# Projection tiles in pairs by seven block products, with the weight sums on VectorE

## The diff under test

The last 38 of the 45 tiles are made in 19 pairs. A pair is two tiles f (columns), two halves d of the input features and, of the tokens, two thirds T1 and T2: of these eight block products only seven are made, by Strassen's scheme. The third T3 is made with four plain products. That is eleven blocks for each pair, each of four feature blocks by three matmuls. The token sums and differences are made once, behind the first tiles (GpSimd adds, VectorE joins and writes the low parts, ScalarE the high parts). For every pair VectorE makes five sums of weight blocks (128x512), the eleven low parts (128x512) and four combinations of a bank with a kept tile (128x352); ScalarE makes the eleven high parts and the other outputs, and applies the tanh or scale of two thirds behind the combinations. A block's parts are made two or three blocks ahead in four slots, the sums three or five ahead in two.

Of the order: attention's head 0 (four tiles) is projected behind the recurrence in place of one merge-gate tile, the six tiles of the second recurrence half are all merge gates, and 16 tiles are left in attention. Loads and buffers are placed anew to fit.

```diff
-        "gla1": heads(0)[0:3] + mg(6, 9),
-        "third": mg(9, 10),
-        "att": [("dg", 0)] + heads(1) + mg(10, 11) + heads(2) + mg(11, 12) + heads(3) + mg(12, 16),
+        "gla1": mg(6, 12),
+        "third": heads(0),
+        "att": heads(1) + heads(2) + mg(12, 14) + heads(3) + mg(14, 16),
...
+    def block(p, x):
+
+        n = BLOCKS * p + x
+        for m in range(n + 1, min(n + 6, BLOCKS * PAIRS)):
+            at_ = divmod(m, BLOCKS)
+            if at_[1] in SUMS and m - SUM_AHEAD[at_[1]] == n:
+                stages.append(("sum",) + at_)
+        for m in range(n + 1, min(n + 4, BLOCKS * PAIRS)):
+            at_ = divmod(m, BLOCKS)
+            if m - PART_AHEAD[at_[1]] == n:
+                stages.append(("part",) + at_)
+        if x == 5:
+            stages.append(("rawfree", p))
+        if n == BLOCKS * PAIRS - 1:
+            stages.append(("split", len(tiles)))
+        stages.append(("block", p, x))
+        if later:
+            stages.append(later.pop(0))
+        if x in UNIT_OF:
+            stages.append(("out", p, x))
+        if x >= 9:
+            t = NSTD + 2 * p + x - 9
+            if tiles[t][0] in POSTED:
+                stages.append(("post", t))
+            finished(t)
+        if p == PAIRS - 1 and x in (7, 10):
+            stages.extend(("bsplit", th) for th in (BORDER[0:1] if x == 7 else BORDER[1:]))
...
+        T1, T2, T3 = (slice(TH * n, TH * (n + 1)) for n in range(3))
+
+        def moving(x):
+
+            if x in (0, 7, 8):
+                return ((SUMH, SUML), XD[0], XD[1])[(0, 7, 8).index(x)]
+            d, cols = {1: (0, T3), 2: (1, T3), 3: (0, T3), 4: (1, T3), 5: (0, T1), 6: (1, T2), 9: (1, T1), 10: (0, T2)}[x]
+            return XH[:, KH * d:KH * (d + 1), cols], XL[:, KH * d:KH * (d + 1), cols]
+
+        CONV = [(0, (0, T1), (1, T2), ALU.add), (7, (1, T1), (0, T1), ALU.subtract), (8, (0, T2), (1, T2), ALU.subtract),
+                (9, (1, T1), (1, T2), ALU.add), (10, (0, T1), (0, T2), ALU.add)]
...
+                elif kind == "part":
+                    p, x = st[1], st[2]
+                    n = BLOCKS * p + x
+                    if x in SUMS:
+                        act.wait_ge(s_sum, 5 * p + SUMS[x] + 1)
+                    elif x < 5:
+                        raw_ready(act, pair_tile(p, (x - 1) // 2))
+                    if n >= 4:
+                        act.wait_ge(s_blk, n - 3)
+                    else:
+                        act.wait_ge(s_unit, units_done(NSTD - 2 + n // 2))
+                    nc.scalar.activation(block_parts(p, x)[0], block_source(p, x), ACT.Copy).then_inc(s_phi, 1)
+                elif kind == "out" and st[2] in (0, 2, 4, 7, 8):
+                    p, x = st[1], st[2]
+                    u = pair_unit(p, UNIT_OF[x])
+                    bank = PJ[u % 2][:, 0:TH]
+                    f = 1 if x in (4, 7) else 0
+                    if x in (2, 4):
+                        place_free(pair_tile(p, f))
+                    act.wait_ge(s_blk, BLOCKS * p + x + 1)
+                    act.wait_ge(s_uout, u)
+                    if x == 0:
+                        nc.scalar.activation(TS[:, :], bank, ACT.Copy).then_inc(s_uout, 1)
+                    else:
+                        tile_part(pair_tile(p, f), T1 if x == 7 else T2 if x == 8 else T3, bank)
...
+                elif st[0] == "ca":
+                    c = st[1]
+                    _, (d0, t0), (d1, t1), op = CONV[c]
+                    if c == 0:
+                        pool.wait_ge(s_xl, 2 * KD_)
+                    if c >= 2:
+                        pool.wait_ge(s_cl, c - 1)
+                    if c:
+                        pool.wait_ge(s_cs, c)
+                    for dst, X in ((conv_sum(c), XH), (conv_place(1), XL)):
+                        last = nc.gpsimd.tensor_tensor(dst, X[:, KH * d0:KH * (d0 + 1), t0].bitcast(F),
+                                                       X[:, KH * d1:KH * (d1 + 1), t1].bitcast(F), op)
+                    last.then_inc(s_ca, 1)
...
+                elif kind == "sum":
+                    p, x = st[1], st[2]
+                    n = 5 * p + SUMS[x]
+                    if x == 0:
+                        raw_ready(dve, pair_tile(p, 0))
+                        raw_ready(dve, pair_tile(p, 1))
+                    if n >= 2:
+                        q, y = divmod(n - 2, 5)
+                        dve.wait_ge(s_plo, BLOCKS * q + list(SUMS)[y] + 1)
+                    (f0, d0), (f1, d1), op = {0: ((0, 0), (1, 1), ALU.add), 5: ((1, 0), (1, 1), ALU.add),
+                                              6: ((0, 0), (0, 1), ALU.add), 9: ((0, 1), (1, 1), ALU.subtract),
+                                              10: ((1, 0), (0, 0), ALU.subtract)}[x]
+                    nc.vector.tensor_tensor(block_source(p, x), raw_block(p, f0, d0), raw_block(p, f1, d1), op).then_inc(s_sum, 1)
+                elif kind == "part":
+                    p, x = st[1], st[2]
+                    hi, lo = block_parts(p, x)
+                    dve.wait_ge(s_phi, BLOCKS * p + x + 1)
+                    nc.vector.tensor_tensor(lo, block_source(p, x), hi.bitcast(F), ALU.subtract).then_inc(s_plo, 1)
+                elif kind == "out" and st[2] in (5, 6, 9, 10):
+                    p, x = st[1], st[2]
+                    u = pair_unit(p, UNIT_OF[x])
+                    bank = PJ[u % 2][:, 0:TH]
+                    dve.wait_ge(s_blk, BLOCKS * p + x + 1)
+                    dve.wait_ge(s_uout, u)
+                    if x < 9:
+                        nc.vector.tensor_tensor(TS[:, :], TS[:, :], bank, ALU.subtract).then_inc(s_uout, 1)
+                    else:
+                        nc.vector.tensor_tensor(raw_output(pair_tile(p, x - 9))[:, T1 if x == 9 else T2], bank, TS[:, :],
+                                                ALU.add).then_inc(s_uout, 1)
+                elif kind == "cs":
+                    c = st[1]
+                    dve.wait_ge(s_ca, c + 1)
+                    nc.vector.tensor_tensor(conv_sum(c), conv_sum(c), conv_place(1), ALU.add).then_inc(s_cs, 1)
+                elif kind == "cl":
+                    c = st[1]
+                    hi, lo = moving(CONV[c][0])
+                    dve.wait_ge(s_ch, c + 1)
+                    nc.vector.tensor_tensor(lo[:, :, :], conv_sum(c), hi[:, :, :].bitcast(F), ALU.subtract).then_inc(s_cl, 1)
...
-            def three(out, wh, wl, xh, xl, first, last):
-
-                nc.tensor.matmul(out, wh, xh, start=first, stop=False)
-                nc.tensor.matmul(out, wh, xl, start=False, stop=False)
-                return nc.tensor.matmul(out, wl, xh, start=False, stop=last)
+            def three(out, wh, wl, xh, xl, first, last, more=False):
+
+                nc.tensor.matmul(out, wh, xh, start=first, stop=False, skip_group_check=more)
+                nc.tensor.matmul(out, wh, xl, start=False, stop=False, skip_group_check=more)
+                return nc.tensor.matmul(out, wl, xh, start=False, stop=last, skip_group_check=more)
...
+                elif kind == "block":
+                    p, x = st[1], st[2]
+                    n = BLOCKS * p + x
+                    start = x in (0, 1, 3, 5, 6)
+                    j = UNIT_OF.get(x, UNIT_OF.get(x + 1))
+                    u = pair_unit(p, j)
+                    if x not in (2, 4):
+                        pe.wait_ge(s_uout, u - 1)
+                    if p == 0 and x in (0, 7, 8, 9, 10):
+                        pe.wait_ge(s_cl, (0, 7, 8, 9, 10).index(x) + 1)
+                    pe.wait_ge(s_plo, n + 1)
+                    wh, wl = block_parts(p, x)
+                    xh, xl = moving(x)
+                    for k in range(KH):
+                        last = three(PJ[u % 2][:, 0:TH], wh[:, k, :], wl[:, k, :], xh[:, k, :], xl[:, k, :],
+                                     start and k == 0, x not in (1, 3) and k == KH - 1, x in (7, 8, 9, 10))
+                    last.then_inc(s_blk, 1)
```

More of the change, by code:

```diff
@@ L36 @@
 KC = T + PAST
+NSTD = 7
+KH = KD_ // 2
+BLOCKS = 11
+UNITS = 9
+SUMS = {0: 0, 5: 1, 6: 2, 9: 3, 10: 4}
+UNIT_OF = {0: 0, 2: 1, 4: 2, 5: 3, 6: 4, 7: 5, 8: 6, 9: 7, 10: 8}
+PART_AHEAD = {x: 2 if x < 3 else 3 for x in range(BLOCKS)}
+SUM_AHEAD = {x: 3 if x == 0 else 5 for x in SUMS}
+BORDER = (2, 0, 1)
+ALIGN = 56
 O_DQ, O_DK, O_DV, O_DG = 0, 512, 1024, 1536
@@ L149, in unit @@
             return
+        if kind == "pair":
+            block(i, th)
+            return
         t = at[kind, i]
         if th == 0:
[L152 to L158, removed]
+            if t < NSTD - 1:
+                stages.append(("split", t + 1))
+            else:
+                stages.extend([("rawload", t + 2), ("sum", 0, 0)])
+        if t == NSTD - 1 and th == 2:
+            stages.extend([("part", 0, 0), ("part", 0, 1)])
+        stages.append(("unit", t, th, 0))
         if later:
@@ L162, in unit @@
         if th == 2:
[L163 to L174, removed]
@@ L176, in stage_list, with finished @@
```

(130 more changed lines are left out.)

184 lines of the change are left out of this document (90 added, 94 removed).

## The program it belongs to

```python
def project(x, g_in, w_in, w_alpha_up, b_alpha):
    xn = rmsnorm(x, g_in)
    h = xn @ w_in
    split_points = [int(o) for o in np.cumsum(IN_SIZES)[:-1]]
    dq, dk, dv, dg, gq, gk, gv, gg, ga, mg = jnp.split(h, split_points, axis=-1)
...
        dq, dk, dv, dg, gq, gk, gv, gg, log_a, mg = project(xp, norm_in_g[l], w_in[l], w_alpha_up[l], b_alpha[l])
        oa = diff_attend_prompt(dq, dk, dv, lam)
        s_p, ob = gla_prompt(gq, gk, gv, log_a)
        xp = merge_branches(xp, oa, ob, dg, gg, mg, da_norm_g[l], gla_norm_g[l], lam_init,
                            w_branch_a[l], w_branch_b[l], w_out[l])
```

## Baseline

| what | value |
| --- | --- |
| median time | 928.63 us |
| profiled execution, its time and span | 929.81 us, 928.0 us |
| TensorE busy (matmuls) | 904.6 us, 97% |
| VectorE busy | 475.1 us, 51% |
| ScalarE busy | 362.1 us, 39% |
| GpSimd busy | 116.8 us, 13% |
| chain that ended last | TensorE 92%, VectorE 2%, DMA 2% |
| granted TensorE clock, mean | 0.999 |

### Its profile

The page is one execution under the profiler, slowest core; times in us unless marked ns, Lnnn a source line. Parts: engine busy times, 40 slices in busy tenths (PEclk is TensorE's granted clock), DMA queues, the critical chain, the costliest instruction groups (busy, mean ns, idle before and its releaser), DMA issues.

```text
span 928.0 us, 16661 instructions
## 1 busy us (share of the span) xinstructions
PE 904.6 (97%) x6664; PEld 832.6 (90%) x6664; DVE 475.1 (51%) x1103; ACT 362.1 (39%) x879; POOL 116.8 (13%) x210
## 2 busy tenths in 40 slices
PE   5999999999999999999999999999999999999997
PEld 4799999989999999999899989998998999988885
DVE  6523477741217776244563555445638775751224
ACT  6655344431335444134443344334425333430011
POOL 2001133310102332000000000000000002530000
PEclk9999999999999999999999999999999999999999
DMA  8021013122110213251132201221114235741222
GB/s 280 8 66 46 24 47 94 47 70 78 46 46 24 67 34 96 60 197 29 41 141 75 68 8 47 75 76 47 47 47 147 86 94 162 214 153 45 91 91 79
DMA packets 85903, 74.11 MB, mean 80 GB/s; under 512 B 4730, under 2 KB 78148, under 8 KB 85572
## 3 DMA queue, kind: packets, MB, share of 16 engines
q1 hardware_dynamic: 85828, 73.06, 25.5%
HBM read 53.32 MB, written 19.73 MB: 79 GB/s over the span
## 4 chain that ended last, share of the span: by engine, by line
PE 92%; DVE 2%; DMA 2%; issue 1%; ACT 1%; POOL 1%; SPq 0%; DVEq 0%; POOLq 0%; ACTq 0%
PE proj_bank L1444 20%; PE proj_bank L1446 19%; PE proj_bank L1445 19%; PE turn_bank L1704 4%; PE score_banks L1671 4%; PE score_banks L1444 4%; PE score_banks L1446 4%; PE score_banks L1445 4%; PE turn_bank L1688 2%; DMA w_raw<-in_w_out 2%; PE turn_bank L1560 1%; PE turn_bank L1619 1%; PE score_banks L1604 1%; PE turn_bank L1622 1%; DVE branch_out L1297 1%
## 5 line engine op out<-in xcount | busy, mean ns | idle before, releaser
L1444 PE MATMUL proj_bank<-x_hi,w_hi 128*128 128x352 f32 x1032 | 342.7, 332 | 0.0
L1446 PE MATMUL proj_bank<-x_hi,w_lo 128*128 128x352 f32 x1032 | 331.8, 322 | 0.0
L1445 PE MATMUL proj_bank<-x_lo,w_hi 128*128 128x352 f32 x1032 | 331.2, 321 | 0.0
L1444 PEld LDWEIGHTS proj_bank<-x_hi,w_hi 128*128 128x128 f32 x1032 | 194.1, 188 | 2.2 <-issue 0.4
L1445 PEld LDWEIGHTS proj_bank<-x_lo,w_hi 128*128 128x128 f32 x1032 | 194.5, 188 | 0.0
L1446 PEld LDWEIGHTS proj_bank<-x_hi,w_lo 128*128 128x128 f32 x1032 | 193.8, 188 | 0.0
L635 DVE TENSOR_TENSOR w_lo<-w_raw,w_hi 128x1024 fp32r<-128x1024 f32 x49 | 59.9, 1222 | 64.9 <-ACT w_hi L631 64.9
L1003 ACT ACTIVATE probs<-score_banks,softmax_stats 128x128 f32<-128x128 f32 (+8 forms) x72 | 51.2, 712 | 77.1 <-DVE softmax_stats L1351 61.2
L1058 POOL TENSOR_TENSOR decays<-log_decay 128x128 f32<-128x128 f32 (+1 forms) x122 | 47.2, 420 | 151.2 <-ACT log_decay L940 151.2
L1073 POOL TENSOR_TENSOR stats<-stats,minus_half 128x1 f32<-128x1 f32 (+1 forms) x36 | 19.7, 547 | 366.5 <-DVE stats L1384 366.5
L1348 DVE TENSOR_REDUCE softmax_stats<-score_banks 128x1 f32<-128x128 f32 (+8 forms) x72 | 51.6, 717 | 18.4 <-PE score_banks L1675 18.1
(11 more groups left out here) (196 smaller groups left out, 1424.3 us busy)
## 6 DMA issues: line engine op xcount, KB each, us to landing
w_raw<-in_w_in SPq DMA_DIRECT2D x44, 512.0 KB, 4.1
merge_tanh_scratch<-feature_stage SPq DMA_DIRECT2D x16, 528.0 KB, 3.1
feature_stage<-merge_tanh_scratch SPq DMA_DIRECT2D x10, 528.0 KB, 3.6
x_rows<-in_x_prompt SPq DMA_DIRECT2D x8, 512.0 KB, 6.6
w_raw<-in_w_out SPq DMA_DIRECT2D x8, 512.0 KB, 4.7
branch_out<-in_x_prompt SPq DMA_DIRECT2D x8, 512.0 KB, 3.6
out<-branch_out SPq DMA_DIRECT2D x8, 512.0 KB, 2.6
tokens_stage<-merge_tanh_scratch SPq DMA_DIRECT2D x6, 528.0 KB, 3.6
```

The source lines that it names most:

```text
L1444: nc.tensor.matmul(out, wh, xh, start=first, stop=False)
L1445: nc.tensor.matmul(out, wh, xl, start=False, stop=False)
L1446: return nc.tensor.matmul(out, wl, xh, start=False, stop=last)
```

## Expected

TensorE was taken to bound the kernel, with VectorE becoming the limit beside the recurrence. 892 us from fewer matmuls, plus 26 in the recurrence, 14 in attention and 5 for handovers gave 937 us, range 914 to 960.

## Timing with the edit

The kernel now needs 7.6% more time.

The kernel after takes 999.39 us (median of 4 runs, 996.41 to 1001.83) against 928.68 us (4 runs) before: ratio 1.0758, 95% interval 1.0728 to 1.0789. It is slower by 71 us, outside the forecast range of 914 to 960 us.

A forecast was written before the change was run, and what follows sets the result against it.

The forecast's parts named there:

- The direction: Whole kernel: slower, 937 us, with chances of 0.62 slower, 0.06 within 0.2% and 0.32 faster.
- the work itself: VectorE, all pairs: about 13 us per pair instead of two 1.22 us splits, 10.7 more each, some 200 us in all.
- VectorE's total: Recurrence stretches: VectorE's 93 and 89 us become the limit over TensorE's 75; TensorE loses about 15 and 11 us.
- the look-ahead of three blocks: Recurrence stretches: making parts three blocks ahead hides some 3 us of TensorE's loss to VectorE.
- TensorE's work: TensorE, nineteen pairs: 132 matmuls per pair instead of 144, 228 fewer at 0.159 us, 36 us less.
- Attention: Third stage and attention: VectorE 271 us against TensorE's 315, but near 90% outside head 0's pairs; 14 us lost.
- The other side: Attention absorbs VectorE's work in gaps, the recurrence loses only what totals force: about 917 us; chance of faster 0.32.
- the 892 of TensorE's need: Whole kernel: TensorE's saving of 36 us alone would give about 892 us.

## Looking back

### Why the prediction was wrong

**The cause.** Most of the 71 us by which the kernel became slower come from VectorE beside the recurrence. Each pair of tiles put 13 us of weight sums, low parts and combinations into VectorE's queue, where two splits of 1.2 us had stood, and there VectorE had neither the time nor the right place for them. The two recurrence halves grew from 90 and 92 to 114 us each. With the sums and low parts made an eighth as wide in these six pairs alone, the kernel came back from 999.4 to 971.2 us; with the sums and the high and low parts of each chunk's first block queued ahead of the recurrence's own instructions, and no work changed, to 977.8; with both to 945.6, and the halves to 89 us each. The 28 and 22 us of the two edits add up, to 54 with both. The last edit moves ScalarE's high parts along with VectorE's instructions; which of the two queues counts more is not shown.

**The direction, and the work itself, were right.** The forecast was slower, by some 200 us more of VectorE's work; VectorE's busy time went from 475 to 677 us. The instructions took 0.68 to 0.69 and 0.52 us, near what their like took in the profile before.

**The step that failed: VectorE's total was taken for the length of the halves.** The prediction put 93 and 89 us of VectorE's work beside the recurrence, took this as the time the work would need, and charged 26 us for both halves against a TensorE at its best. By the reckoning of 0.159 us for each matmul taken away, 58 us were lost there. VectorE was busy for 89 us of each half, but the halves took 114. That the 89 agrees with the forecast is partly chance: the prediction's stretches were 81 us long, not the 90 and 92 us of the halves as measured. Over a whole half TensorE needed 84 to 86 us by the reckoning, so VectorE's total forces only 3 to 5 us of the 28 to 30 lost in each. The rest is waiting and the clock: in the first half TensorE was idle for 23.7 us (10.2 for low parts, 9.6 for the recurrence's outputs, 3.2 for ScalarE's outputs, 0.7 for a decayed key), against 1.5 before.

A sum of busy times is a lower bound only. Here VectorE works through the recurrence's instructions of a chunk in one run of 6.6 us, in order, while TensorE had parts for at most three blocks of 1.9 us in hand. When those were used it idled for up to 3.7 us at a time, and VectorE in its turn stood idle for 25 us of each half, 13 of them for TensorE's results and 9 for ScalarE's high parts. The splits before stood a whole tile ahead, 11.4 us of matmuls. The prediction named the look-ahead of three blocks, and used it only as 3 us of relief. That place in the queue counts apart from time is shown by the edit that only moves the parts: over the kernel the waits for low parts went from 22.7 to 2.3 us.

**A term left out: the clock.** The prediction had TensorE's work fall by 36 us. Its busy time fell by 4.7 us. After an idle stretch of 3.25 us in one chunk the granted clock was 0.50, the lower level of 1.2 GHz, from 171.5 to 174.6 us, and matmuls started 0.29 us apart instead of 0.159. The Trainium skill, "TensorE: Matmul & The Clock Gate", section "HAM oscillation — how this bites in real kernels", says of a kernel that waits for transfers between its matmuls that the idle gaps bring TensorE's clock down each time; the trace agrees for this stretch, with another kind of wait. Over the kernel the mean clock was 0.967, against 0.999 before, and 31.5 us of busy time are put down to it: nearly half of the net loss. With thin sums and low parts queued first the clock in both halves was 1.00 again and TensorE needed 82.4 us for the matmuls that had taken 90.6.

**A term left out: the stretch ahead of the recurrence, +12 us.** The conversions of the tokens (their sums and differences, and the high and low parts of these) were counted as nothing. With them left out the kernel took 989.2 us, and the recurrence began at 107.5 us instead of 120.5 (108.5 before).

**Attention, near in size and wrong in cause.** The prediction charged 14 us for VectorE at 90% of the time; 21 us were lost by the reckoning of 0.159 us per matmul. From 490 to 750 us, though, VectorE was busy for 217 of 260 us and TensorE still for 255, at the full clock. 12 us of idle time lie between 750 and 780 us, where the pairs end. Branch B's input, loaded back at 749 us and landed 10 us later, holds ScalarE there for 6.2 us, and through it VectorE and TensorE. Without that wait the kernel took 992.9 us and attention 7.4 us less. 3 of the 21 us belong to the order of the tiles: attention with plain tiles in nearly the same order was 3 us longer than reckoned as well. The rest was not taken apart.

**The other side.** The prediction said that without losses beyond the totals 917 us could come out. With VectorE's part of the blocks nearly gone from the halves (sums and low parts thin and queued first, combinations copied by ScalarE) the kernel still took 943.1 us, 51 above the 892 of TensorE's need. The halves were 4 and 2 us above their need. Elsewhere the conversions cost 10 us, the load 6.5 and the order 3.4 (931.9 us with plain tiles). If these add, about 25 us, most of it in attention and in the stretches between, remain unassigned.

### What to carry to other kernels

When a product is cut into smaller blocks, everything that is prepared "so many blocks ahead" comes nearer in time: compare that look-ahead, in microseconds, with the longest run of other work in the preparing engine's queue, not with the engine's busy share. Where in-order engines feed each other, the sum of the fullest one is a lower bound; here 89 us of VectorE's work made 114. An idle gap of TensorE can cost twice, once for the gap and once for the matmuls at the lower clock behind it: here 71 us of idle time and 31.5 us of slower matmuls.

### What the runs showed of the hardware that was not expected

Some VectorE instructions took about five times as long beside a GpSimd addition. Scaling a tile of 1024 fp32 columns took VectorE 0.74 to 0.75 us in every case before and after but one: the last, of 32 partitions, took 3.68 us in the kernel after, where GpSimd had just begun the first token sum. Behind the first tiles the same happened to q_decayed and decays, which otherwise take 0.68 and 0.69 us. The kernel after:

```profile
30.39 3.68 DVE L1354 TENSOR_SCALAR x_rows<-x_rows,stats 32x1024 f32<-32x1024 f32 x1
...
29.90 3.64 POOL L1298 TENSOR_TENSOR branch_out<-x_hi 128x1408 f32<-128x1408 f32 x1 [2.01 <-DVE x_lo L1364]
...
87.56 3.39 DVE L1492 TENSOR_TENSOR q_decayed<-decays,gla_q 128x512 f32<-128x512 f32 x1
90.98 3.60 DVE L1494 TENSOR_TENSOR decays<-decays,gla_k 128x512 f32<-128x512 f32 x1
94.51 0.68 DVE L1492 TENSOR_TENSOR q_decayed<-decays,gla_q 128x512 f32<-128x512 f32 x1
...
87.16 3.25 POOL L1298 TENSOR_TENSOR branch_out<-x_hi 128x1408 f32<-128x1408 f32 x1
90.36 3.67 POOL L1298 TENSOR_TENSOR branch_out<-x_lo 128x1408 f32<-128x1408 f32 x1
```

Each of the three ended 0.5 to 0.6 us behind the end of the addition in whose time it began, about as if it had stood still until then. Not every instruction did: x_lo, of which one operand comes from PSUM, kept its 0.52 us beside the next addition, from 33.49 to 37.11 us. With the conversions of the tokens left out, and GpSimd's additions with them, the scaling took 0.75 us at most and q_decayed and decays 0.68 and 0.69 us, so it is the conversions that bring the delay. The Trainium skill, "GPSIMD Engine Reference", section "1. Specifications", says that GpSimd shares its SBUF interfaces with VectorE and contends with VectorE instructions in a 2-port mode or with two inputs in SBUF; q_decayed and decays, with two inputs in SBUF, agree, and whether the scaling runs in such a mode no run here shows. TensorE waited 1.8 us for the scaled rows.
